# Reordering the rows of each weight unit in DRAM: the i-th rows of sixteen DMA engines side by side

**Profiler page.** How to read it: one execution, slowest core, us unless ns; L and a number is a source line. 1 busy time by engine, 2 the same in 40 slices (tenths; PEclk the granted TensorE clock), 3 DMA queues, 4 the chain that set the end, 5 groups by cost and what they waited for, 6 DMA issues and landing times.

```text
span 1231.9 us, 15027 instructions; the slowest of 8 cores (1228.5 to 1231.9 us)
## 1 busy us (share of the span) xinstructions
PE 1025.6 (83%) x6586; PEld 410.3 (33%) x6586; DVE 479.7 (39%) x764; ACT 101.9 (8%) x237; POOL 37.7 (3%) x68
## 2 busy tenths in 40 slices
PE   0568798898899899999899898889888887777676
PEld 0355454747422233333232222222222222232222
DVE  5766655546521222353331100040938385411002
ACT  0000010000000101011011000020000101014001
POOL 0000000000000000000000100020100102000001
PEclk9988899999977788999899999999999999999999
DMA  9999999999999999999999999999999999999994
GB/s 295 337 338 342 334 340 343 339 339 342 339 338 343 335 340 340 334 337 342 339 335 343 334 338 340 332 343 338 335 333 343 342 333 343 343 337 338 343 341 155
DMA packets 57507, 410.47 MB, mean 333 GB/s; under 512 B 6394, under 2 KB 6906, under 8 KB 8162
## 3 DMA queue, kind: packets, MB, share of 16 engines
q1 hardware_dynamic: 57442, 409.52, 97.9%
HBM read 408.21 MB, written 1.28 MB: 332 GB/s over the span
## 4 chain that ended last, share of the span: by engine, by line
DMA 66%; PE 30%; DVE 2%; SPq 1%; issue 0%; ACT 0%; DVEq 0%; ACTq 0%
DMA raw<-weights 66%; PE bank L416 19%; PE bank L510 3%; PE bank L513 2%; PE bank L469 2%; PE bank L598 1%; PE bank L434 1%; SPq L355 1%; PE bank L540 1%; DVE acc L851 0%; PE bank L562 0%; DVE acc_odd L851 0%; PE bank L550 0%; PE bank L541 0%; PE bank L563 0%
## 5 line engine op out<-in xcount | busy, mean ns | idle before, releaser
L416 PE MATMUL bank<-raw,h 128*32 128x512 f32 (+1 forms) x3840 | 471.0, 639 | 47.2 <-DMA raw<-weights 44.0
L416 PEld LDWEIGHTS bank<-raw,h 128*32 128x32 f32 (+1 forms) x3840 | 117.5, 113 | 340.5 <-issue 254.2
L851 DVE SCALAR_TENSOR_TENSOR acc<-raw,cond,acc 128x512 f32<-128x512 f32 x168 | 125.6, 748 | 197.7 <-DMA raw<-weights 197.6
L510 PE MATMUL bank<-h,raw 128*128 128x256 f32 x512 | 122.6, 399 | 26.6 <-DMA raw<-weights 26.6
L513 PE MATMUL bank<-raw,h 128*128 128x512 f32 x256 | 122.1, 630 | 22.0 <-DMA raw<-weights 22.0
L851 DVE SCALAR_TENSOR_TENSOR acc_odd<-raw,cond,acc_odd 128x512 f32<-128x512 f32 x168 | 125.2, 745 | 0.0
L510 PEld LDWEIGHTS bank<-h,raw 128*128 128x128 f32 x512 | 100.7, 200 | 47.9 <-DMA raw<-weights 33.5
L416 PE MATMUL bank<-raw,o 128*32 128x512 f32 (+1 forms) x768 | 88.0, 596 | 10.4 <-DMA raw<-weights 10.1
L469 PE MATMUL bank<-raw,uc 128*64 128x512 f32 x256 | 63.4, 617 | 25.6 <-DMA raw<-weights 25.5
L469 PE MATMUL bank<-raw,h 128*64 128x512 f32 x256 | 61.6, 603 | 23.2 <-DMA raw<-weights 23.1
L1031 DVE TENSOR_TENSOR products<-u,cw 128x1612 f32<-128x1612 f32 x32 | 58.7, 1835 | 56.6 <-POOL u L1140 56.6
(11 more groups left out here) (113 smaller groups left out, 410.2 us busy)
## 6 DMA issues: line engine op xcount, KB each, us to landing
raw<-weights SPq DMA_DIRECT2D x383, 1024.0 KB, 30.5
cached<-cached SPq DMA_DIRECT2D x4, 640.0 KB, 28.1
x<-xT SPq DMA_DIRECT2D x2, 1024.0 KB, 28.9
raw<-weights SPq DMA_DIRECT2D x2, 512.0 KB, 28.5
cw<-conf_w SPq DMA_DIRECT2D x1, 496.0 KB, 31.0
new_k<-k_own SPq DMA_DIRECT2D x1, 416.0 KB, 29.3
new_v<-v_own SPq DMA_DIRECT2D x2, 208.0 KB
yT<-z SPq DMA_DIRECT2D x4, 104.0 KB, 1.7
```

Of the source, the lines that this page charges most:

```text
L416: mm = pe.matmul(bank[a][T32 * c:T32 * c + hi - lo, 0:CHUNK], tokens[:, lo:hi], w[:, c, :], start=k == 0, stop=k == last)
L510: mm = pe.matmul(out[:, b * TL:(b + 1) * TL], w[:, t, at:at + P], h[:, kk, :], start=kk == 0 and b == 0, stop=kk == KD - 1 and b == 1)
L851: dve.scalar_tensor_tensor(to[:], w[:, t, :], cond[:, kk:kk + 1], to[:], ALU.mult, ALU.add)\
```

**Timings so far.**

| | us |
|---|---|
| measured time, median of 3 | 1230.99 (1230.65 to 1231.36) |
| the profiled execution's own time | 1233.68 |
| its span on the slowest core | 1231.9 |
| spans of the eight cores | 1228.5 to 1231.9 |
| TensorE matmul busy, slowest core | 1025.6 (83%) |
| VectorE busy, slowest core | 479.7 (39%) |
| DRAM to SBUF and back, mean | 333 GB/s, 410.47 MB |

**Reference program.**

```python
def reference(x_prompt, x_sample, cache_k, cache_v, c, c_ctx, w_ada, b_ada, ...):
    for l in range(DEPTH):                        # DEPTH = 2, D_MODEL = 2048
        sh_c, sc_c, gt_c = adaln(c_ctx, w_ada[l], b_ada[l])     # w_ada: 2048 x 6144 per layer
        sh_s, sc_s, gt_s = adaln(c, w_ada[l], b_ada[l])
        h_p = y_p * (1.0 + sc_c) + sh_c
        h_s = y_s * (1.0 + sc_s) + sh_s
        if l % 2 == 0:      # w_in_even: 2048 x 16384, w_out_even: 4096 x 2048
            o_p, k_p, v_p = even_context(h_p, w_in_even[e], conv_short_w[e], w_out_even[e])
            o_s = even_latent(h_s, cache_k[:, e], cache_v[:, e], w_in_even[e], conv_short_w[e],
                              rpb[e], w_out_even[e])
        else:               # w_in_odd: 2048 x 12288, w_out_odd: 4096 x 2048
            o_p = odd_mixer(h_p, w_in_odd[o], ..., w_out_odd[o])
            o_s = odd_mixer(h_s, w_in_odd[o], ..., w_out_odd[o])
        y_p = layernorm(ALPHA * y_p + gt_c * o_p, ln_g[l], ln_b[l])
        y_s = layernorm(ALPHA * y_s + gt_s * o_s, ln_g[l], ln_b[l])
    return (y_p, y_s, new_k, new_v)
```

**Modification.** The 128 rows of a unit are reordered in DRAM. Row i (0 to 7) of DMA engine e (0 to 15), which is the row of partition 8e + i, moves from row 8e + i of the unit to position e of the i-th stretch of 128 KB. So a unit is now 8 stretches of 16 rows without a gap, and 512 bytes lie between two stretches, where they lay between two rows before. The transfer's DRAM side becomes an access pattern of three dimensions (16 engines, 8 rows, 2048 floats), with steps of 8 KB and of 128 KB + 512 bytes. The SBUF side, the number of transfers, their order, their bytes and the length of the contiguous pieces (8 KB) stay as they are, and so do all other engines' instructions.

```diff
-PITCH = SLOT + P
+ENGINES = 16
+EACH = P // ENGINES
+PITCH = ENGINES * SLOT + P
 RAW = 11
...
             def load(n):
                 if n >= RAW:
                     used(sp, UNITS[n - RAW])
+                rows = weights[n, :, 0:ENGINES * SLOT].rearrange("i (e m) -> e i m", e=ENGINES)
                 if n == len(UNITS) - 1:
 
                     for half, landed in enumerate((unit_landed[n % RAW], last_half)):
                         cols = slice(SLOT // 2 * half, SLOT // 2 * (half + 1))
-                        sp.dma_start(raw[n % RAW][:, cols], weights[n, :, cols]).then_inc(landed, 16)
+                        sp.dma_start(raw[n % RAW][:, cols], rows[:, :, cols]).then_inc(landed, 16)
                     return
-                sp.dma_start(raw[n % RAW][:], weights[n, :, 0:SLOT]).then_inc(unit_landed[n % RAW], 16)
+                sp.dma_start(raw[n % RAW][:], rows).then_inc(unit_landed[n % RAW], 16)
...
-    weights = np.zeros((len(UNITS), P, PITCH), np.float32)
+    weights = np.zeros((len(UNITS), EACH, PITCH), np.float32)
+
+    def to_unit(n, rows):
+        rows = rows.reshape(ENGINES, EACH, SLOT).transpose(1, 0, 2)
+        weights[n, :, 0:ENGINES * SLOT] = rows.reshape(EACH, ENGINES * SLOT)
 
     def put(n, rows_by_block):
 
         k, _, m = rows_by_block.shape
-        weights[n, :, 0:SLOT] = rows_by_block.transpose(1, 0, 2).reshape(P, k * m)
+        to_unit(n, rows_by_block.transpose(1, 0, 2).reshape(P, k * m))
...
-            weights[n, :, 0:SLOT] = rows.reshape(P, -1, P)[:, wide_columns(kind, i), :].reshape(P, SLOT)
+            to_unit(n, rows.reshape(P, -1, P)[:, wide_columns(kind, i), :].reshape(P, SLOT))
```

**Effect.** New time over old: 1.322, so slower.

| | before | after |
|---|---|---|
| measured time, median | 1230.93 us (1230.65 to 1231.36) | 1644.51 us (1619.06 to 1680.84) |
| ratio | | 1.322 (95% interval 1.317 to 1.327) |
| span, slowest core | 1231.9 us | 1617.2 us |
| spans of the eight cores | 1228.5 to 1231.9 us | 1451.5 to 1617.2 us |
| TensorE matmul busy, slowest core | 1025.6 us | 1109.7 us |

What follows compares the result with a forecast made beforehand. The prediction took the weight stream to bound the kernel, with TensorE near second. A gain of 3 us in the stream and nothing given back gave 1231 - 3 = 1228 us, range 1210 to 1247.

Steps and rivals of the forecast that it cites:

- the weight stream bounds the kernel: Hardware queue's packets fill 97.9% of sixteen engines' span; DMA share 1.00 at 337 to 339 GB/s from 30 to 930 us.
- the whole effect is the rate of the stream: No byte, packet, transfer or instruction changes; 402.7 MB at 339 GB/s take 1188 us, each 1% of rate worth 12 us.
- only changes which DRAM addresses the sixteen engines read at one time: In the weight transfers: sixteen places 68 KB apart before, one stretch of 128 KB after, nothing else different.
- the 68 KB between the engines' places: Claimed distance in DRAM between the places the sixteen engines read at one time before the change.
- the steady rate looks like a ceiling of the memory or of the engines: Weight stream before: rate steady to 0.6% between stretches with different work, so a ceiling rather than random collisions.
- 3 us, 0.25% of the rate: Forecast gain on the weight stream: 1231 - 3 = 1228 us, with nothing given back elsewhere; chance of faster 0.40.
- the strongest way to the slower side: Engines in step 8 KB apart meet in the same memory parts: rate 1.5% lower, 1249 us; chance of slower 0.27.

**Why the prediction was wrong.**

**The main cause.** The loss comes from the shape of the transfer's DRAM pattern, not from where the rows lie in DRAM. The new order made the DRAM side a pattern of 16 by 8 rows in place of 128 rows. The old row order read with such a 16-by-8 pattern (4 KB more behind every eighth row) took 1600.25 us, beside 1231.54 us for the kernel before; the old order without any gap, in a pattern of 128 rows, took 1232.99 us. A third dimension as such is harmless: with 128 as the slowest of three, the kernel took 1255.31 us in packets of half the length. And a kernel with two dimensions and the layout of before, but each unit brought by two transfers of 64 partitions, took 1651.88 us, where the same number of transfers over all 128 partitions took 1263.41 us. What these runs show is which shapes are slow. That the shape acts by deciding which partitions each of the sixteen engines serves stays the author's conjecture; no run shows that division.

**What the packets show.** In the changed kernel 98% of the 8 KB packets take 321 to 640 ns, where 69% took at most 320 ns before, with 309 ns as the commonest; the stream falls to 222 GB/s in its worst slices, near the 212 GB/s that sixteen engines would move at 2 x 309 ns for each packet (an estimate from that packet time). The run with two transfers of 64 partitions has the same floor, with slices of 213 to 236 GB/s in its slow spells. The shape alone doesn't fix the rate: core 4 ran from 30 to 330 us at 325 GB/s and core 5 at 230, with the same program and layout. What a slow packet waits for is not shown: no record names its engine, its partition or the place where it is held up, and no run shows what starts or ends a spell.

One more thing in the traces goes with the shape. In the changed kernel the end of one packet and the start of the next can often be joined into the chain of one engine: eight packets of 8 KB, then one of 4 bytes. A group of eight on core 5 took 579, 528, 526, 616, 600, 512, 524 and 614 ns: after four packets the times come back. Over the 920 groups that could be joined so on this core, in stretches of 20 us taken every 40 us, packets four places apart in a group differ by 6 ns in the median (correlation 0.95), and neighbours by 57 ns (0.60). The old order of rows read with the 16-by-8 pattern has it too (4 ns and 0.91, beside 56 ns and 0.27), so it isn't made by the rows' places in DRAM. In the kernel before there is nothing of it (correlation -0.03 over 584 groups). So in the new shape a packet's time goes with its place among four, and in the old shape it doesn't. What it is that comes back after four packets isn't shown. The groups say that an engine takes eight rows of a unit in both kernels, but not which eight, and the joining goes by times alone.

Point by point:

- That the weight stream bounds the kernel, and that the whole effect is the rate of the stream: right. 410.47 MB at the new mean of 254 GB/s are 1616 us, and the span is 1617.2 us. VectorE was as busy as before (481.6 us beside 479.7), and its scaled sums waited 358.3 us for the weights in place of 197.6. TensorE was busy for 1109.7 us in place of 1025.6, at a mean granted clock of 0.892 in place of 0.947, but the chain that ended last lies on it for 12%, not 30%.
- That the change "only changes which DRAM addresses the sixteen engines read at one time": this step failed. The count of transfers, packets and bytes was indeed the same, but from that the prediction concluded that nothing else changed. The new shape alone, with the rows nearly where they were before, took 1600.25 us. The number of packets doesn't show which engine takes which partition. Nor did any row show the premise that engine e has the eight consecutive partitions 8e to 8e + 7 before the change, and no run shows it; so the 68 KB between the engines' places, which the prediction starts from, are not shown either. The rhythm of four (correlation 0.95 after, -0.03 before) says that more changed than the addresses in DRAM, as the old row order in the new shape has it too (0.91).
- That the steady rate looks like a ceiling of the memory or of the engines: wrong for the change. Taking away all the gaps of the old order moved the time by 0.1%, but that is all that was tried of the layout in the old shape. The forecast takes 3 us, 0.25% of the rate, off the 1231 us: no row or run shows that term, and in its place the runs showed a loss: 1619.06 us or more for the changed kernel, and 1600.25 us for the old row order in the 16-by-8 pattern, beside 1231 us for the kernel before. And the steady rate belonged to the transfer shape from which it was read: the changed kernel had slices a third lower, 222 beside 339 GB/s, and on core 4 also one of 375.
- That the strongest way to the slower side is engines 8 KB apart meeting in the same parts of the memory, for 1.5%: the wrong mechanism, and no run shows the 1.5%. It was also left out of the range, as its own 1249 us lie above 1247. With 8.5 KB from row to row, the new order still took 1633.71 us, and with 12 KB, 1636.24 us. The range of 1210 to 1247 us was built around DRAM alone, and so it had no place for a loss of a third.

What stays open: whether the new DRAM order, read in a shape as fast as the old one, would be any faster; that wasn't tried. No run gave the two sides of a transfer the same slowest dimension of 16, so a cost of unequal slowest dimensions (16 and 128) as such isn't excluded by a run of its own; the run with two transfers of 64 partitions has equal ones and is as slow. Which engine takes which partitions, what a slow packet waits for, and why the rate comes and goes in spells, no record shows.

**What to carry to other kernels.**

The shape of a transfer's access pattern is more than a list of addresses: here 16 by 8 rows in place of 128 cost 30% in the same row order (1600.25 beside 1231.54 us). The cause behind that is not shown. What was fast here had the 128 partitions as the slowest dimension on both sides and one transfer over all of them, so start from that shape; if a tile has to be cut, cut it by columns (here +2.5%) and not by partitions (+34%). When bytes, packets and DMA share are unchanged but the time of one packet has moved from a sharp value to a broad band up to twice it (here from 309 ns to 321 to 640 ns), try the shape of the transfer before you look at DRAM addresses.

**What the runs showed that was not expected.**

- The gaps between rows in DRAM had next to no effect: gaps of 512 bytes between 8 KB rows or none gave 1231.54 and 1232.99 us in the good shape, and in the bad one gaps of 512 and 4096 bytes gave 1633.71 and 1636.24 us, within the 1619.06 to 1680.84 us of the four executions without a gap.
- In the bad shape the rate drifts over hundreds of microseconds, between 222 and 342 GB/s on one core, and the cores part: their spans were 1451.5 to 1617.2 us, where they had been within 3.4 us of each other.
- While the other cores ran at 223 to 255 GB/s, core 4 of the changed kernel reached slices of 368 and 375 GB/s, above the 346 that was its most before. So the steady 339 GB/s of before were not the limit of one core's own engines.
- Kernels with packets of 4 KB in place of 8 KB were slower by 1.8% with the same number of transfers (1255.31 beside 1232.65 us), and by 2.5% with twice as many (1263.41 us).
